# A feed-forward pair by seven half-size block products, with block sums on VectorE

## The diff under test

One new stage, `seven_products`, takes the place of the two `linear` stages. It works on 256 output features and 512 tokens at a time (32 such steps, 16 for up and 16 for down). The weight block of 1024 rows is split by even and odd 128-row tiles and by its two output tiles, the activations by the same tiles and by the two halves of the 512 tokens. A 2x2 by 2x2 block product is then formed from seven block products where `linear` forms eight: each is four matmuls of 128x128 by 128x256. VectorE forms four sums of weight blocks per step, four sums of activation blocks per source (one source for the up product, four for the down product), the partial sums out of PSUM, and the last operation on each output tile: the squared ReLU, now one instruction, or the gated addition to `xT`. ScalarE copies two half-banks per step. A weight piece is counted as two uses in place of four.

```diff
--- before.py
+++ after.py
@@ -213,6 +213,11 @@
 
     v = w.rearrange("(k p) n -> p k n", p=P)
     return [(v[:, i * KT:(i + 1) * KT, s * HALF:(s + 1) * HALF], 4) for i in range(v.shape[1] // KT) for s in range(2)]
+
+def in_sweeps(pieces):
+
+    return [(source, 2) for source, _ in pieces]
 
 class Modulations:
@@ -3416,6 +3421,184 @@
     return c
 
+def seven_products(core, ctx, stream, name, units, normed=()):
+
+    nc = core.nc
+    B = core.bank
+    HT = T // 2
+    N = 4 * len(units)
+    S, half_sum, third, T0, T1 = bufs(nc, ctx, name, S=[P, 2, 4, 4, P], half_sum=[P, 2, HT], third=[P, HT],
+                                      T0=[P, 3, 4, HT], T1=[P, 3, 4, HT])
+    (product, weights_summed, values_summed, first_copied, corner_copied, halved, thirded, corner, low, high,
+     finished) = sems(nc, ctx, *(f"{name}_{s}" for s in (
+         "product", "weights_summed", "values_summed", "first_copied", "corner_copied", "halved", "thirded", "corner", "low",
+         "high", "finished")))
+    block = ctx.enter_context(nc.Block())
+    base = stream.base()
+    piece_base = stream.taken
+    sums_of = {}
+    for u, unit in enumerate(units):
+        sums_of[u] = sums_of[u - 1] if u and unit["src"] is units[u - 1]["src"] else (sums_of[u - 1] + 1 if u else 0)
+    values = lambda u: (T0, T1)[sums_of[u] % 2]
+    bank = lambda n, i: B[4 * (n % 2) + i][:, 0:HT]
+    A, FIRST, SECOND = range(3)
+
+    def quadrants(w, n):
+
+        cols = lambda tile: slice((2 * (n % 2) + tile) * P, (2 * (n % 2) + tile + 1) * P)
+        return [[w[:, half::2, cols(tile)] for half in range(2)] for tile in range(2)]
+
+    def corners(unit):
+
+        src = unit["src"]
+        return [[src[:, half::2, HT * side:HT * side + HT] for side in range(2)] for half in range(2)]
+
+    @block.sync
+    def _(sp):
+        stream.load(sp, N // 2)
+
+    @block.gpsimd
+    def _(pool):
+        for n in normed:
+            n.clear(pool)
+
+    @block.tensor
+    def _(pe):
+        for n in normed:
+            n.sums(pe)
+        for n in range(N):
+            u = n // 4
+            if n % 2 == 0:
+                w = stream.take(pe)
+            (a11, a12), (_, a22) = quadrants(w, n)
+            (b11, t3), (b21, b22) = corners(units[u])
+            s1, s2, s3, s4 = (S[:, n % 2, i] for i in range(4))
+            t1, t2, t4 = (values(u)[:, i] for i in range(3))
+            if n >= 2:
+                pe.wait_ge(corner_copied, n - 1)
+                pe.wait_ge(high, n - 1)
+
+            def run(into, left, right, start, stop):
+                for k in range(4):
+                    if normed and n == 0 and right is b11:
+                        normed[-1].wait(pe, 2 * k)
+                    if units[u]["ready"] is not None and n % 4 == 0 and right is b11:
+                        units[u]["ready"](pe, k)
+                    mm = nc.tensor.matmul(bank(n, into), left[:, k, :], right[:, k, :], start=start and k == 0,
+                                          stop=stop and k == 3, skip_group_check=True)
+                return mm
+
+            run(0, a11, b11, True, True).then_inc(product, 1)
+            pe.wait_ge(weights_summed, 4 * n + 3)
+            pe.wait_ge(values_summed, 4 * sums_of[u] + 3)
+            run(1, s2, t2, True, True).then_inc(product, 1)
+            run(2, s3, t3, True, True).then_inc(product, 1)
+            run(3, s1, t1, True, True).then_inc(product, 1)
+            pe.wait_ge(first_copied, n + 1)
+            run(0, a12, b21, False, True).then_inc(product, 1)
+            pe.wait_ge(thirded, n + 1)
+            pe.wait_ge(values_summed, 4 * sums_of[u] + 4)
+            run(2, a22, t4, False, True).then_inc(product, 1)
+            pe.wait_ge(corner, n + 1)
+            pe.wait_ge(weights_summed, 4 * n + 4)
+            run(3, s4, b22, False, True).then_inc(stream.product, 1)
+
+    @block.scalar
+    def _(act):
+        for n in normed:
+            n.scalar(act)
+        for n in range(N):
+            act.wait_ge(product, 6 * n + 1)
+            if n >= 2:
+                act.wait_ge(halved, n - 1)
+            nc.scalar.copy(half_sum[:, n % 2, :], bank(n, 0)).then_inc(first_copied, 1)
+            act.wait_ge(product, 6 * n + 5)
+            if n >= 2:
+                act.wait_ge(finished, 2 * (n - 2) + 2)
+            nc.scalar.copy(units[n // 4]["into"](2 * n)[:, 0:HT], bank(n, 0)).then_inc(corner_copied, 1)
+
+    @block.vector
+    def _(dve):
+        vec, tt = nc.vector, nc.vector.tensor_tensor
+        for n in normed:
+            n.vector(dve)
+
+        def weigh(n):
+            w = stream.landed(dve, piece_base + n // 2)
+            (a11, a12), (a21, a22) = quadrants(w, n)
+            s1, s2, s3, s4 = (S[:, n % 2, i] for i in range(4))
+            if n >= 2:
+                dve.wait_ge(stream.product, base + n - 1)
+            tt(s1, a21, a22, ALU.add).then_inc(weights_summed, 1)
+            tt(s3, a11, a21, ALU.subtract).then_inc(weights_summed, 1)
+            dve.wait_ge(weights_summed, 4 * n + 1)
+            tt(s2, s1, a11, ALU.subtract).then_inc(weights_summed, 1)
+            dve.wait_ge(weights_summed, 4 * n + 3)
+            tt(s4, a12, s2, ALU.subtract).then_inc(weights_summed, 1)
+
+        def add_values(u, i):
+            (b11, b12), (b21, b22) = corners(units[u])
+            t1, t2, t4 = (values(u)[:, j] for j in range(3))
+            if i == 0:
+                if sums_of[u] >= 2:
+                    before = next(v for v in range(len(units) - 1, -1, -1) if sums_of[v] == sums_of[u] - 2)
+                    dve.wait_ge(stream.product, base + 4 * before + 4)
+                if normed and u == 0:
+                    normed[-1].wait(dve, KT - 1)
+                if units[u]["ready"] is not None:
+                    units[u]["ready"](dve, 3)
+                tt(t1, b12, b11, ALU.subtract).then_inc(values_summed, 1)
+            elif i == 1:
+                dve.wait_ge(values_summed, 4 * sums_of[u] + 1)
+                tt(t2, b22, t1, ALU.subtract).then_inc(values_summed, 1)
+            elif i == 2:
+                dve.wait_ge(values_summed, 4 * sums_of[u] + 1)
+                tt(b12, b22, b12, ALU.subtract).then_inc(values_summed, 1)
+            else:
+                dve.wait_ge(values_summed, 4 * sums_of[u] + 2)
+                tt(t4, b21, t2, ALU.subtract).then_inc(values_summed, 1)
+
+        weigh(0)
+        for i in range(4):
+            add_values(0, i)
+        weigh(1)
+        for n in range(N):
+            u = n // 4
+            tile, other = (units[u]["into"](2 * n + i) for i in range(2))
+            part = half_sum[:, n % 2, :]
+            dve.wait_ge(product, 6 * n + 2)
+            dve.wait_ge(first_copied, n + 1)
+            tt(part, part, bank(n, 1), ALU.add).then_inc(halved, 1)
+            dve.wait_ge(halved, n + 1)
+            dve.wait_ge(product, 6 * n + 3)
+            tt(third[:], part, bank(n, 2), ALU.add).then_inc(thirded, 1)
+            dve.wait_ge(thirded, n + 1)
+            dve.wait_ge(product, 6 * n + 4)
+            tt(other[:, HT:], third[:], bank(n, 3), ALU.add).then_inc(corner, 1)
+            if u + 1 < len(units) and sums_of[u + 1] != sums_of[u]:
+                add_values(u + 1, n % 4)
+            dve.wait_ge(product, 6 * n + 6)
+            tt(other[:, 0:HT], part, bank(n, 2), ALU.add).then_inc(low, 1)
+            dve.wait_ge(stream.product, base + n + 1)
+            tt(tile[:, HT:], part, bank(n, 3), ALU.add).then_inc(high, 1)
+            dve.wait_ge(corner, n + 1)
+            dve.wait_ge(low, n + 1)
+            units[u]["finish"](2 * n + 1, other).then_inc(finished, 1)
+            dve.wait_ge(high, n + 1)
+            dve.wait_ge(corner_copied, n + 1)
+            units[u]["finish"](2 * n, tile).then_inc(finished, 1)
+            if n + 2 < N:
+                weigh(n + 2)
+    return finished
+
 def store_out(core, xT, ident, out):
 
     nc = core.nc
@@ -3512,8 +3695,8 @@
                     for d in range(2):
                         hgrn_direction(core, d, hq, f[d], K[d], total[d], v_tm, hT, ident, a["y_dram"],
                                        first_out if d else None)
-                late = Stream(core, late_ctx, "late", 3, stacked_halves(a["w_out_3"][0]) + halves(a["w_up_3"][0])
-                              + stacked_halves(a["w_down_3"][0]), side="right")
+                late = Stream(core, late_ctx, "late", 3, stacked_halves(a["w_out_3"][0])
+                              + in_sweeps(halves(a["w_up_3"][0]) + stacked_halves(a["w_down_3"][0])), side="right")
                 mixed_out(core, late, first_w, first_loaded, hT, y_ssd, y_hg, c["hg_norm_w"], gs, ones, hq, xT, mod[:, 16:24])
 
             def add_gated(first):
@@ -3524,21 +3707,21 @@
                 return ("vector", emit)
 
         with ExitStack() as s:
-            (up,) = bufs(nc, s, "b3", up=[P, 32, T])
-            (squared,) = sems(nc, s, "up_squared")
-
-            def emit(i, b, bank):
```

(26 more changed lines are left out.)

## What the kernel has to compute

```python
# third block, feed-forward part (names shortened)
h = rmsnorm(x, norm_mlp_w) * (1 + scale) + shift       # [512, 1024]
up = h @ w_up                                          # [512, 4096]
up = square(relu(up))
x = x + gate * (up @ w_down)                           # [512, 1024]
out = rmsnorm(x, final_norm_w)
```

## The kernel as it stood

| what | value |
|---|---|
| median time | 3814.83 us |
| the three times | 3814.66, 3814.83, 3820.02 us |
| span of the profiled execution, first to last instruction | 3809.0 us |
| mean granted TensorE clock over the span | 0.946 |
| PE (TensorE matmul) busy | 3508.2 us, 92% |
| PEld (TensorE weight load) busy | 1686.7 us, 44% |
| DVE (VectorE) busy | 1387.6 us, 36% |
| ACT (ScalarE) busy | 722.9 us, 19% |
| POOL (GpSimd) busy | 253.6 us, 7% |
| the two products, from the first up matmul to the end of the down matmuls | 3337.4 to 3782.5 us |

### Its profile

One profiled execution on the slowest core, in us unless ns is written; L12 is line 12 of the kernel. 1 busy time (PEld: TensorE's weight loads), 2 busy tenths in 40 slices (PEclk: granted clock), 3 DMA queues, 4 the chain that ended last, 5 costly groups with the idle time before them and its releaser, 6 DMA issues. The chain is left out here.

```text
span 3809.0 us, 31136 instructions
## 1 busy us (share of the span) xinstructions
PE 3508.2 (92%) x11346; PEld 1686.7 (44%) x11346; DVE 1387.6 (36%) x2316; ACT 722.9 (19%) x1453; POOL 253.6 (7%) x342
## 2 busy tenths in 40 slices
PE   7996889999994999999999999598999989999998
PEld 3444444444442444444444444245544687444443
DVE  5892622694224110111111011566444377211111
ACT  1102311012102100101101011225454364010000
POOL 0000012000001000000000000200000484000000
PEclk8995599999996999999999999799999999999999
DMA  6870018221116999999999996414323002212120
GB/s 221 282 234 13 24 71 321 79 76 66 49 56 276 352 397 405 386 403 390 400 395 394 404 387 241 154 46 120 105 89 111 20 26 84 88 60 73 67 88 22
DMA packets 210271, 711.44 MB, mean 187 GB/s; under 512 B 16863, under 2 KB 28528, under 8 KB 175350
## 3 DMA queue, kind: packets, MB, share of 16 engines
q1 hardware_dynamic: 183990, 633.15, 44.4%
q0 software_dynamic: 13584, 48.44, 3.5%
q10 hardware_dynamic: 12592, 28.46, 2.0%
HBM read 656.12 MB, written 53.89 MB: 186 GB/s over the span
## 5 line engine op out<-in xcount | busy, mean ns | idle before, releaser
L2026 PE MATMUL bank<-moe_gu,all_hT 128*128 128x512 f32 x1088 | 470.8, 593 | 0.3 <-ACT all_hT L2130 0.3
L2224 DVE TENSOR_SCALAR all_hT<-bank 128x512 f32<-128x512 f32 x51 | 35.3, 692 | 852.7 <-PE bank L2032 697.7
L1482 PE MATMUL bank<-all_hT,early_w 128*128 128x512 f32 x768 | 333.1, 596 | 6.7 <-ACT all_hT L645 6.7
L2026 PEld LDWEIGHTS bank<-moe_gu,all_hT 128*128 128x128 f32 x1088 | 207.1, 190 | 261.0 <-issue 260.3
L2064 PE MATMUL bank<-moe_dn,moe_rows 128*128 128x512 f32 x544 | 237.9, 595 | 4.2 <-ACT moe_rows L2144 4.2
L2045 PE MATMUL bank<-moe_gu,all_hT 128*64 128x512 f32 x1088 | 236.5, 592 | 0.4 <-issue 0.4
L1482 PEld LDWEIGHTS bank<-all_hT,early_w 128*128 128x128 f32 x768 | 146.9, 191 | 192.5 <-issue 190.9
L1374 PE MATMUL bank<-all_hT,late_w 128*128 128x512 f32 x512 | 222.6, 598 | 5.9 <-ACT all_hT L555 5.9
L1374 PE MATMUL bank<-b_up,late_w 128*128 128x512 f32 x512 | 220.0, 592 | 1.7 <-PEq L1340 1.7
L2064 PEld LDWEIGHTS bank<-moe_dn,moe_rows 128*128 128x128 f32 x544 | 102.0, 190 | 130.2 <-issue 122.0
L1524 DVE SCALAR_TENSOR_TENSOR b_conv<-conv_ya,all_table,b_conv 128x512 f32<-128x512 f32 x240 | 159.4, 747 | 0.0
(11 more groups left out here) (635 smaller groups left out, 4327.3 us busy)
## 6 DMA issues: line engine op xcount, KB each, us to landing
moe_gu<-in_w_gu_dram SPq DMA_DIRECT2D x136, 2048.0 KB, 13.8
moe_dn<-in_w_dn_dram SPq DMA_DIRECT2D x68, 2048.0 KB, 13.5
early_w<-in_w_in_dram SPq DMA_DIRECT2D x13, 2048.0 KB, 8.1
expert_rows<-b_z POOLq DMA_DIRECT2D x49, 512.0 KB, 20.2
mods_w<-in_w_mod_dram SPq DMA_DIRECT2D x48, 512.0 KB, 4.9
mods_w<-in_ada_w_dram SPq DMA_DIRECT2D x48, 512.0 KB, 5.3
late_w<-in_w_up_dram SPq DMA_DIRECT2D x8, 2048.0 KB, 9.0
late_w<-in_w_down_dram SPq DMA_DIRECT2D x8, 2048.0 KB, 7.8
```

The source lines that it names most:

```text
L1482: mm = nc.tensor.matmul(bank(n)[:], w[:, k, (n % 4) * P:(n % 4 + 1) * P], hT[:, k, :], start=(k == 0), stop=(k == KT - 1))
L2026: mm = nc.tensor.matmul(B[bank][:], xb2[:, k, :], gu[:, q, kk, col:col + HALF], start=(k == 0), stop=False)
L2224: vec.tensor_scalar(g, gate[:], SWIGLU_LIMIT, None, ALU.min).then_inc(clipped, 1)
```

## On the chip

New time over old: 0.9875, so faster.

The changed kernel takes 3768.74 us at the median of four executions, against 3814.74 us before, measured beside it: 46.0 us less. The ratio is 0.9875, with a 95% interval of 0.986 to 0.9891. The table sets the two profiled executions side by side; their spans differ by 40.4 us.

What follows compares the result with a forecast made beforehand. TensorE was taken to bound both products. Terms: 57 gained, 8 and 2 lost at the start, 1.2 lost in the tail, 1.7 gained at the boundary, 47 us in all; forecast 3768 us, range 3757 to 3786.

Steps and rivals of the forecast that it cites:

- records: 1024 whole ones become 1792 half-size ones: Both products on TensorE: 1792 records of 256 columns need 385 us in place of 442.6, 57 us less.
- TensorE waits at the start, and starts slow: Start of the products: waiting for VectorE's first sums loses about 8 us, a second slow-clock start perhaps 2 more.
- two stages become one: Between up and down products: the stage boundary of 1.7 us goes away.
- last operations after the last product: Tail of the products: two more operations, about 1.2 us lost.
- half the columns, half the time, as the weight load stays hidden: TensorE records in both products: a 256-column record takes half of 0.430 us if its weight load stays hidden.
- the sums fit into a step of 12.0 us: Steady steps: VectorE's work fits within TensorE's 12.0 us per step, so TensorE should not wait there.
- bound of 8.8 us of sums in a step: VectorE in each step: weight sums and the other operations counted together take at most 8.8 us.
- The strongest danger named: Products' records: weight load and semaphore waits hold each at 0.25 us, needing 448 us, total about 3830 us; slower given 0.05.

## Afterwards

### Why the prediction was right, and which terms were off

The prediction was 3768 us, 46.8 below before; the measured median is 3768.7, 46.0 below, and 3767.0, 47.7 below, by the executions that the ratio 0.9875 compares. The main cause of the gain is that TensorE, which bounds both products without a pause, works through one product in eight less. With an eighth, unused product put back into every step, and all sums kept, the kernel took 3823.5 us, 56.5 us more, and the two products in the trace 55.0 us more. With eight plain products of half size in the one stage, and no sums, it took 3815.3 us, the same as before (ratio 1.0006, interval 0.9997 to 1.0016): neither the size of the products nor the single stage gives anything.

The terms, one by one, by the two profiles:

| term | predicted us | measured us |
|---|---|---|
| records: 1024 whole ones become 1792 half-size ones | 57 gained | 52.7 gained |
| TensorE waits at the start, and starts slow | 10 lost | 8.1 lost |
| two stages become one | 1.7 gained | 1.9 gained |
| last operations after the last product | 1.2 lost | 1.0 lost |
| the norm after the products | not named | 1.6 lost |
| sum | 47 gained | 43.9 gained |

The boundary of the two stages is measured by the starts of the records around it, 2.27 and 0.50 us apart where two pitches are 0.86 (a pitch is the distance between the starts of two records that follow without a pause).

- **Records.** The step "half the columns, half the time, as the weight load stays hidden" was right as a mechanism. At the full clock the whole records of the down product started 0.42917 us apart, so that 1024 of them are 439.5 us; half-size ones started 0.21583 us apart (374.69 us for 1736), so that 1792 are 386.8. The term was too large by 4 us, because it took 442.6 us of busy time for the whole records: 2.7 us of that are the slow start of the stage, which stays, and a half-size record costs 1.2 ns more than half. The fixed part of a record is 2 x 0.21583 - 0.42917 = 0.0025 us. The Trainium skill, "TensorE: Matmul & The Clock Gate", in "Wait — 56ns, not 53.3ns?", gives a fixed cost of about 2.5 ns per matmul at the full clock; the trace agrees, with 2.5.
- **VectorE.** The step "the sums fit into a step of 12.0 us" was right: a step took 12.09 us, VectorE was busy for 50 to 54% of the time, and TensorE waited for a sum once in the 397 us. The bound of 8.8 us of sums in a step was loose: VectorE was busy for 6.1 us of an up step and 6.5 of a down step, as the operations of half width took 0.42 us and not 0.69 (the gated addition took 0.75, above the 0.69 allowed for it). With each weight sum formed twice the time was 3769.5 us against 3767.0, within the noise, and only that one wait grew, from 4.1 to 6.7 us. Room in the mean is not the measure, though: with the doubled sums VectorE had a partial sum done 0.7 us before TensorE asked for it, where the changed kernel has 2.8 us.
- **The start.** The forecast had TensorE wait at the start for VectorE's first sums. The first step took 22.86 us in place of 56 x 0.2158 = 12.08: 10.8 us lost, of which before had lost 2.7 too. TensorE's second product began 9.4 us after its first; the forecast said 9.8. What followed ran slow a second time: the next 16 records took 3356.92 - 3350.38 = 6.54 us, where 16 at the full clock take 3.45, 3.1 us lost, which the prediction put at 2. The prediction counted the wait against a start at full speed and forgot that the old start was slow too; that is why its 10 us became 8.1. With the first step done as eight plain products, so that the sums are formed under it, that step took 16.51 us, 6.35 us less, and the kernel 3762.4 us, 4.6 us less by the medians with intervals that overlap.
- **The strongest danger named**, a half-size record held at 0.25 us by its weight load, did not come. A weight load took 190 ns and lies inside the 216 ns of the record before: 256 loads are 48.6 us of busy time with 6.6 us of gaps, 26 ns each. The Trainium skill, "TensorE: Matmul & The Clock Gate", in "Step-by-step: what each phase is for", says that the weights of the next tile load while the matmul of this one runs; the trace agrees.
- **The miss outside the stage.** The final norm's first eight matmul records took 5.40 us after and 3.70 before, and the norm's span from its first constant to the first matmul behind it grew from 3799.03 - 3782.72 = 16.3 us to 3758.67 - 3740.74 = 17.9. The longer tail on VectorE is not paid once, but again in the clock: TensorE's pause before those matmuls was 2.97 us in place of 1.98, and their mean granted clock 0.68 in place of 1.00.

So the total is nearer to the forecast than its terms: the record term was 4 us too good, the start 2 us too bad, and the norm's 1.6 us was missing. That the forecast lies within 1 us of the median is luck besides, as three executions of the changed kernel spread from 3765.2 to 3770.4 us. The forecast also rounds down twice (442.6 - 385 is 57.6, and its terms add up to 47.5), and by its own figures the sums are done at 3347.1 us, not 3347.2. The measured terms sum to 43.9 us by the two profiled executions; the medians differ by 46.0 or 47.7, and the spans by 40.4, as the products began 3.6 us later in one of them, after stages that the change doesn't touch.

### What to carry to other kernels

Where TensorE runs without a pause and another engine idles, a seven-product block scheme can pay most of its eighth, even in float32 and with half the width per matmul: here the two products became 45.5 us shorter, of the 54.9 us that are an eighth of the whole records' 439.5. The weight load fitted under one record (190 ns under 216); what the scheme costs where it doesn't is not shown. Place each sum by the moment TensorE asks for it, not by the engine's mean load, and look at the two ends: the first sums had nothing to hide under and cost 6.3 us, which one plain step at the start gave back. When a term is taken from a group's busy time, take out first what the stage's start at a slow clock added, since that part doesn't scale with the work.

### What the runs showed of the hardware that was not expected

A pause of TensorE of 2.97 us before the final norm's matmuls was followed by the slow clock, one of 1.98 us was not. The rows of these matmuls, after and then before (start us, us, engine, line, idle before):

```profile
3741.64 5.40 PE L476 MATMUL bank<-all_hT,all_ones 128*128 128x512 f32 x8 [2.97 <-ACT all_hT L549]
```

```profile
3783.62 3.70 PE L471 MATMUL bank<-all_hT,all_ones 128*128 128x512 f32 x8 [1.98 <-ACT all_hT L544]
```

And their windows, after and then before (busy us of PE, PEld, DVE, ACT, POOL with counts; granted clock; DMA share, GB/s):

```profile
3741.60:3747.00 5.40, 5.36 (x9) 2.34 (x10) 1.38 (x2) 3.62 (x7) 0.00 (x0) 0.68 0.01 2
```

```profile
3783.60:3787.10 3.50, 3.48 (x8) 1.59 (x9) 0.69 (x1) 3.50 (x7) 0.00 (x0) 1.00 0.00 0
```

The engine had run without a pause at the full clock for hundreds of microseconds in both. The granted clock of these matmuls is 0.68 in the mean after the longer pause, a mixture of the levels 1.2 and 2.4 GHz, and 1.00, the level of 2.4 GHz, after the shorter one. In the kernel with eight plain products the pause was 2.38 us and those matmuls took 3.7 us, as before. In the kernel with an eighth product added, with doubled weight sums and with a plain first step it was 2.97 us each time, and they took 5.2, 6.7 and 5.4 us. So one microsecond of added tail cost 1.5 to 3.0 us more behind it: the price of a pause can't be read from its own length, and it differed between traces with the same pause.

At the full clock a whole float32 matmul of the program, two records, took 0.8583 us for 512 columns, 1.68 ns per column, which is about four periods of 2.4 GHz (1.67 ns). The Trainium skill, "FP8 and Floating Point Precision", in "TensorE Precision Notes", has true FP32 as four passes through the array; the trace agrees.
